# Deferred gated products and another set of seven-product slabs in a two-block forward pass

## The edit

The gated product of slab m - 1 is issued on VectorE behind the taps of slab m; the last follows the loop. The first sums of the down-projection's weights are issued in front of the modulation tiles of slab 20, and in the second block's gated layer one slab sooner. Of slabs 3 to 18 of the last layer, four (6, 10, 14 and 18) become plain; in layers 0 to 2 the five seven-product slabs sit at 4, 7, 10, 13 and 16 in place of 4, 7, 11, 14 and 18.

```diff
-UP_SEVENS = {("sw_up", 0): range(3, KF), ("ff_up", DEPTH - 1): range(3, 19)}
+UP_SEVENS = {("sw_up", 0): range(3, KF), ("ff_up", DEPTH - 1): [m for m in range(3, 18) if m % 4 != 2]}
 for layer in range(DEPTH - 1):
-    UP_SEVENS["ff_up", layer] = (4, 7, 11, 14, 18)
+    UP_SEVENS["ff_up", layer] = (4, 7, 10, 13, 16)
...
-                def one(m):
+                def taps(m):
...
                     else:
                         ins.then_inc(free_dve, 1)
                         dve.wait_ge(free_dve, before[sec]["dve"] + m + 1)
+
+                def product(m):
+
                     dve.wait_ge(silu_done.sem, silu_done.now(dve) + m + 1)
                     tt(A[:, m, :], C[:, m % 4, 0, :], C[:, m % 4, 1, :], ALU.mult).then_inc(g_ready.sem, 1)
...
                     up_value_sums(sec, m)
                     up_weight_sums(sec, m + 2)
-                    one(m)
+                    taps(m)
+                    if m:
+                        product(m - 1)
+                    if m == KF - 2:
+                        weight_sums(("ff_down", i), 0)
                     if i + 1 < DEPTH and 0 < m < KF - 1:
                         ada_next(n + 2 * m - 2)
                         ada_next(n + 2 * m - 1)
                     if m in (8, 16):
                         value_sums(m // 8 - 1, made)
-                    elif m == KF - 2:
-                        weight_sums(("ff_down", i), 0)
+                product(KF - 1)
                 silu_done.skip(dve, KF)
                 value_sums(2, made)
...
                     if m in (10, 18):
                         value_sums(m // 8 - 1, made)
-                    elif m == KF - 1:
+                    elif m == KF - 2:
                         weight_sums(("sw_down", 0), 0)
                     product(m)
```

## What the kernel has to compute

```python
def conv_ffn(h, w_up, conv_w, conv_b, w_down):      # FF_DIM = 2816, CONV_W = 3
    S = h.shape[1]
    a = h @ w_up
    pad = jnp.pad(a, ((0, 0), (CONV_W - 1, 0), (0, 0)))
    y = conv_b
    for j in range(CONV_W):
        y = y + conv_w[j] * pad[:, j:j + S, :]
    gate, val = jnp.split(y, 2, axis=-1)
    return (jax.nn.silu(gate) * val) @ w_down

def swiglu(h, w_gate, w_up, w_down):
    return (jax.nn.silu(h @ w_gate) * (h @ w_up)) @ w_down
```

## Baseline

| | before |
|---|---|
| time, median of 3 runs | 2836.26 us (2836.19 to 2837.91) |
| the profiled execution | 2836.14 us, span 2834.2 us |
| TensorE matmul busy | 2740.9 us, 97% |
| VectorE busy | 1414.7 us, 50% |
| ScalarE busy | 431.0 us, 15% |
| one tap on VectorE (L2315, from PSUM) | 476 ns |
| one sum of weights (L1986 to L1989, into UW) | 683 to 692 ns, four a slab |
| one gated product (L2327) | 425 ns, 88 of them |
| one tile of modulation weights (L2174) | 1219 ns |

### One profiled run, no edit

One profiled execution on the slowest core, in us unless ns is written; L12 is line 12 of the kernel. 1 busy time (PEld: TensorE's weight loads), 2 busy tenths in 40 slices (PEclk: granted clock), 3 DMA queues, 4 the chain that ended last, 5 costly groups with the idle time before them and its releaser, 6 DMA issues.

```text
span 2834.2 us, 50686 instructions
## 1 busy us (share of the span) xinstructions
PE 2740.9 (97%) x21964; PEld 2152.7 (76%) x21964; DVE 1414.7 (50%) x3220; ACT 431.0 (15%) x873; POOL 93.0 (3%) x180
## 2 busy tenths in 40 slices
PE   8999999999999999999999999999999999998987
PEld 7889898999898989889898899988435324742634
DVE  4558875888364886226876758756410111010011
ACT  2112104210223220201111200021000000100001
POOL 0111100110000110000000000000000000000000
PEclk9999999999999999999999999999999999999999
DMA  9778843885425885434444344445999999999996
GB/s 363 280 285 298 309 159 108 309 311 204 164 89 189 301 308 180 149 137 160 144 156 161 119 149 170 163 156 195 375 427 425 427 427 426 413 426 427 426 427 276
DMA packets 96905, 752.28 MB, mean 265 GB/s; under 512 B 10416, under 2 KB 11952, under 8 KB 41776
## 3 DMA queue, kind: packets, MB, share of 16 engines
q1 hardware_dynamic: 71344, 656.80, 59.2%
q0 software_dynamic: 25344, 92.29, 8.7%
HBM read 748.00 MB, written 1.05 MB: 264 GB/s over the span
## 4 chain that ended last, share of the span: by engine, by line
PE 66%; DVE 20%; DMA 10%; ACT 2%; issue 1%; DVEq 0%; SPq 0%; ACTq 0%
PE ps L771 12%; PE ps L1410 12%; PE ps L1448 6%; PE ps L675 6%; DVE B L2174 5%; DVE C L2315 5%; PE ps L752 4%; PE ps L1153 4%; PE ps L811 3%; PE ps L921 3%; PE ps L705 2%; DMA ring<-w_moe_up 2%; PE ps L829 2%; PE ps L1278 2%; DMA HT<-w_moe_up 2%; PE ps L1076 2%
## 5 line engine op out<-in xcount | busy, mean ns | idle before, releaser
L675 PE MATMUL ps<-HT,ring 128*128 128x256 f32 x2240 | 488.7, 379 | 0.0
L675 PEld LDWEIGHTS ps<-HT,ring 128*128 128x128 f32 x2240 | 423.8, 190 | 57.5 <-issue 1.0
L2885 DVE TENSOR_TENSOR C<-C,ps 128x256 f32<-128x256 f32 (+1 forms) x80 | 30.8, 387 | 370.4 <-ACT C L1873 370.4
L2174 DVE SCALAR_TENSOR_TENSOR B<-B,cact 128x1024 f32<-128x1024 f32 x160 | 188.7, 1219 | 7.7 <-DMA B<-w_ada 7.7
L771 PE MATMUL ps<-A,UW 128*128 128x128 f32 x1200 | 145.5, 279 | 8.4 <-DVE UW L1989 8.4
L771 PEld LDWEIGHTS ps<-A,UW 128*128 128x128 f32 x1200 | 140.4, 195 | 9.9 <-DVE UW L1989 9.9
L1153 PE MATMUL ps<-HT,ring 128*128 128x256 f32 x640 | 143.8, 380 | 0.0
L771 PE MATMUL ps<-A,ring 128*128 128x128 f32 x1060 | 133.9, 275 | 0.0
L1153 PEld LDWEIGHTS ps<-HT,ring 128*128 128x128 f32 x640 | 120.2, 190 | 16.8 <-issue 1.2
L1410 PE MATMUL ps<-B 128*32 128x512 f32 (+1 forms) x1216 | 122.1, 554 | 6.4 <-DMA B<-w_moe_up 6.4
L771 PEld LDWEIGHTS ps<-A,ring 128*128 128x128 f32 x1060 | 126.3, 192 | 0.2
(11 more groups left out here) (536 smaller groups left out, 4199.6 us busy)
## 6 DMA issues: line engine op xcount, KB each, us to landing
ring<-w_ff_up SPq DMA_DIRECT2D x88, 1024.0 KB, 4.9
B<-w_ada POOLq DMA_DIRECT2D x144, 512.0 KB, 6.0
B<-w_moe_up SPq DMA_DIRECT2D x32, 2048.0 KB, 25.0
ring<-w_moe_up SPq DMA_DIRECT2D x32, 2048.0 KB, 25.8
ring<-w_ff_down SPq DMA_DIRECT2D x36, 1024.0 KB, 4.9
A<-w_moe_up SPq DMA_DIRECT2D x16, 2048.0 KB, 25.1
HT<-w_moe_up SPq DMA_DIRECT2D x16, 2048.0 KB, 26.0
UW<-w_moe_up SPq DMA_DIRECT2D x16, 2048.0 KB, 25.6
```

The source lines that it names most:

```text
L675: last = mm(bank[:, j * n:(j + 1) * n], ring[:, slot, k * 256 + j * P:k * 256 + j * P + P], src[:, k, :], start=(k == 0), stop=(k == KD - 1))
L2174: return stt(out=w, in0=w, scalar=1.0, in1=cact[:, :], op0=ALU.mult, op1=ALU.mult, accum_out=mod[:, n:n + 1])
```

## Measured

Run time went down by 0.75%.

| | before | after |
|---|---|---|
| time, median of 4 runs | 2836.23 us (2835.69 to 2837.91) | 2814.39 us (2813.28 to 2817.05) |
| ratio | 1 | 0.9925, 95% interval 0.991 to 0.994 |
| span of the profiled execution | 2834.2 us | 2811.6 us |

The kernel became 21.8 us faster by the medians, and 22.6 us by the two spans: outside the range of 2818 to 2831 us and nearly twice the 12 us forecast.

A forecast was written before the change was run, and what follows sets the result against it. TensorE's idle time was taken as the loss. Last layer 9.1 us, counted as 8, layers 0 to 2 3.6 us, gated layer at most half a microsecond: about 12 us less, 2824 us; range 2818 to 2831 us.

The forecast's parts named there:

- The bound: Up-projections: TensorE nearly fills the time with VectorE just behind; the loss is TensorE's idle time, 8.4 us in the last layer.
- banks of PSUM that come free late: Up-projections: banks come free only after the taps, named beside the sums of weights; no size of its own.
- Layers 0 to 2: the term: Layers 0 to 2: only idle time to be had, 1.2 us each, 3.6 us in all, taken from one layer 0 stretch.
- The last layer: the price: Last layer's up-projection: four more plain slabs, 6.91 us against 6.28 us for one of seven products, cost TensorE 2.5 us.
- the amount: Last layer: 8.4 us idle plus 3.2 us of clock less 2.5 us gives 9.1 us, of which 8 is counted.
- The last layer: the means: Last layer: 12 us of silu waits regained and four of sixteen sums dropped bring VectorE to about TensorE's pace.
- The gated layer of the second block: the term: Second block's gated layer: a gain of at most half a microsecond.
- The strongest way to the other side: Closer sevens make TensorE wait in layers 0 to 2, 3.2 us each; last layer keeps gaps: 2848 us; slower 0.03.

## Afterwards

### Why the prediction was wrong

The forecast was 12 us less, the result 22 us less. The main cause of the gain is that TensorE no longer waits for VectorE's sums of weights: the waits of before were 17.2 us idle in all (8.4 for sums of up-projection slabs in the last layer, 8.8 for sums of down-projection parts), each of the 15 cost about 0.26 us beyond its idle time (a slab with 0.85 us of it took 7.36 us, an unbroken one 6.25), and two of them were followed by matmuls at a lower clock, which cost 2.96 and 1.64 us. After the change none of these waits is on the list of TensorE's waits. Less the 2.6 us for four more plain slabs, that makes 23 us, against 22.4 us gained in the five feed-forward layers.

**The bound was read rightly.** The forecast said that TensorE's idle time is the loss and not VectorE's busy time. The traces agree: the chain that ended last ran through VectorE for 20% of the span before and 3% after, some 480 us, and the span fell by 22.6 us. The forecast also named banks of PSUM that come free late; no wait of TensorE in these stages is put down to them.

**Layers 0 to 2: the term was mis-sized.** The forecast counted 1.2 us a layer, 3.6 us in all, from one window of layer 0. The gain was 2.5 us a layer, 7.5 us in all. The window ended before a second wait of 1.05 us, at the next part of the same down-projection, and the forecast left out what each wait costs beyond its idle time: 1.21 + 1.05 + 2 x 0.26 = 2.8 us. Some 0.2 us of it is left after the change, where the nine seven-product parts take 8.93 + 42.92 us in layer 0 and 51.66 us in the last layer. The direction was right and so was the means, VectorE's wait for the silu: with the gated product issued behind the next slab's taps and nothing else changed, these layers took 193.62 to 193.63 us like the full change, and without this deferral, with all the rest in place, 196.1 to 196.2 us in two of them and 197.7 us in the third.

**The last layer: the price was right, the amount was not.** Four plain slabs more were said to cost 2.5 us, and cost 2.6. The gain was 10.95 us against the 8 counted. The forecast took 8.4 us of idle time and 3.2 us of clock, and of their sum less the price, 9.1 us, kept 8 as if part of the waits would stay. All of them went, and the eight waits cost 8 x 0.26 = 2.1 us beyond what the rows show as idle.

**The last layer: the means was wrong.** The forecast let the deferral and the four dropped slabs together bring VectorE to TensorE's pace. With the slab set alone, and every product still waiting for its silu, this layer gained 10.9 us, as much as with the whole change. With the deferral alone it gained 6.8 us: sixteen seven-product slabs still ask 6.82 us of VectorE each, TensorE does one in 6.25, and the waits stay. So the two are not two parts of a sum; the set is enough, and the deferral adds nothing measurable behind it.

**The gated layer of the second block: the term was a guess.** The forecast gave the earlier first sums at most half a microsecond and had no row for it. They gave 4.0 us: VectorE made the sums one step late, after the wait for the last slab, and TensorE waited 2.11 us for them, lost some 0.26 us more, and then ran 24 matmuls in 4.58 us instead of 2.94. With that one line changed and nothing else the stretch fell from 188.22 to 184.22 us. The 1.6 us of clock in it did not occur in every execution of this code; without them the gain is 2.4 us, still far above the half microsecond.

The misses add up: 3.9 us in layers 0 to 2, 3.0 us in the last, 3.5 us in the gated layer, 10.4 us, against 10.3 us between the forecast of 12.1 and the 22.4 us of the five layers.

**The strongest way to the other side did not come.** It said that seven-product slabs closer together would leave VectorE no slack in layers 0 to 2, so that TensorE would wait there for sums. VectorE had slack there after the change: from 208 to 345 us it waits 10.6 us for ScalarE's middle taps and TensorE not at all.

Of the clock, the rows show two levels. Behind the wait of 3.50 us in the last layer before, the granted clock was 0.50 from 1380 to 1384 us, which is 1.2 of 2.4 GHz, and 1.00 again from 1388 us on. The page "TensorE: Matmul & The Clock Gate" of the Trainium skill, in the section "Wait — 56ns, not 53.3ns?", gives 106.7 ns from one matmul of 128 columns to the next at the lower clock and 55.6 ns at the higher, a ratio of 1.92. The trace agrees with the ratio: 24 recorded matmuls of 128 columns took 5.49 us at the lower clock and 2.94 us at the higher, both behind a wait, a ratio of 1.87. It does not have these times: a recorded float32 matmul of 128 columns took 6.25 / 56 = 0.112 us here at the higher clock, twice the 55.6 ns.

### What to carry to other kernels

Where two engines run side by side at nearly the same load, list every wait of the one that bounds the stage, in all stages that the change touches, and add to each what it costs beyond its idle time and what the clock does behind it; neither the other engine's busy time nor its share of the chain says what there is to win. To see which part of a change is at work, compare the two engines' work per period: a part that brings the helper below the bounding engine is enough by itself (here the slab set in the last layer, the deferral in layers 0 to 2). What only reorders the helper's work while it never waits moves the wait and not the end: in layer 0, with the first sums made earlier but without the deferral, waits of 1.21 and 1.05 us became one of 2.56 us. In the gated layer the helper itself waited for the last slab, and there the earlier sums took the wait away.

### What the runs showed of the hardware

The clock behind a wait of about the same length does not always fall. In the gated layer it fell behind a wait of 2.11 us in the kernel before (granted clock 0.63 in the 4.6 us behind it) and did not behind one of 2.12 us in the kernel with the deferral alone (1.00), where the stretch was shorter by 1.6 us with the same code. Without the deferral it did not fall in layer 0 behind 2.56 us, and did in layer 2 behind 2.58 us. The two waits of the gated layer, before and with the deferral alone:

```profile
1798.56 4.58 PE L771 MATMUL ps<-B 128*128 128x128 f32 x24 [2.11 <-DVE B L1989]
```

```profile
1785.12 2.94 PE L771 MATMUL ps<-B 128*128 128x128 f32 x24 [2.12 <-DVE B L1989]
```

The same 24 matmuls take 4.58 us or 2.94 us. So a wait of 2 to 2.6 us had a price of its own and, in some executions, 1.4 to 1.6 us more; the 4.0 us gained in the gated layer would have been 2.4 us in an execution like the second. What decides it was not tried.

Nor does a loss of clock always lengthen a stage. In the kernel with only the gated layer's sums moved, the last layer runs the same code as before, and behind its wait of 3.50 us the 24 matmuls took 4.43 us in place of 5.49. The layer took 199.87 us all the same, against 199.81 us before: TensorE's waits for sums there came to 9.6 us in place of 8.4. VectorE set the pace of that stage, and what TensorE did not lose to the clock it lost to waiting.
